# A two-layer hybrid decoder step on eight cores: the order of norm steps, sums and gate groups around the mixer's items

### What is the reference?

```python
xn = rms_norm(x, g[0]); proj = xn @ w_in
hb, hc, hh, u, gc, gr = jnp.split(proj, cuts, axis=-1)
ya, new_a = causal_dwconv(hc * hh, buf_a, conv_a_w)
y_conv = (hb * ya) @ w_conv_out
uc, new_b = causal_dwconv(u, buf_b, conv_b_w)
hseq, h_last = rg_lru(uc + conv_b_b, h0, ...)        # block-diagonal gates, then a scan
y_rnn = hseq @ w_rnn_out
z = jax.nn.sigmoid(gc) * y_conv + jax.nn.sigmoid(gr) * y_rnn
x = x + rms_norm(z @ w_mix_out, g[1])
x = x + rms_norm(cross_attend(rms_norm(x, g[2]), mk, mv, w_q_x, w_o_x), g[3])
gate, up = jnp.split(rms_norm(x, g[4]) @ w_ffn_in, 2, axis=-1)
x = x + rms_norm((jax.nn.silu(gate) * up) @ w_ffn_out, g[5])
```

### What was edited?

The order of the schedule is changed, and a few buffers with it. Ahead of the first items stand only tile 0's norm and the memory's; those of tile 1 and the sample become `left`. The gate matrices (`bd`) are loaded behind the first four weight blocks. Tile 3's first norm stands one gate group sooner. The sums of a norm lag by 3 steps for the sample too, and by 5 for tiles 1 and 3 at a pass's end. The numbers of left steps between items change by pass. In a second pass two more pairs of gate groups of the first tile stand ahead of the first `yr`. Norm sums at a pass's end stay out of banks 6 and 7. In attention one `pt` goes ahead of a `sc` and a `pn`. The sample has four square buffers, and its normalised scores lie in two unused tiles of `RS`.

```diff
--- before.py
+++ after.py
@@ -177,7 +177,7 @@
         self.T3 = sb("T3", [128, 3, TMPW])
         self.T7 = sb("T7", [128, (NTMP - 3) * TP + 4])
         self.sq = sb("sq", [128, 6, TP], BF16)
-        self.sqS = sb("sqS", [128, 2, TS], BF16)
+        self.sqS = sb("sqS", [128, 4, TS], BF16)
         self.ucb = sb("ucb", [128, 2, TP], BF16)
         self.wring = sb("wring", [128, NW, WBLK], BF16)
         self.sK = sb("sK", [128, NCH, NMEM], BF16)
@@ -233,14 +233,13 @@
         s = [("prologue",)]
         for t in (0, 1, SMP):
             s.append(("load0", t))
-        for t in (0, 1, SMP):
-            s += self.pre_steps(t, 0, 0)
+        s += self.pre_steps(0, 0, 0)
         s.append(("mem",))
         s += [("mT", 0), ("mT", 1)]
-        self.left = []
+        self.left = self.pre_steps(1, 0, 0) + self.pre_steps(SMP, 0, 0)
         self.hooks = []
         pre2, pre3 = self.pre_steps(2, 0, 0), self.pre_steps(3, 0, 0)
-        self.extra = [[("load0", 2)], pre2 + [("spill", 2, 0), ("load0", 3)], [], pre3 + [("spill", 3, 0)]]
+        self.extra = [[("load0", 2)], pre2 + [("spill", 2, 0), ("load0", 3)], pre3 + [("spill", 3, 0)], []]
         for l in range(DEPTH):
             for p, tiles in enumerate(((0, 1), (2, 3))):
                 s += self.pass_steps(l, p, tiles)
@@ -252,9 +251,10 @@
         out = []
         for c in range(NCH):
             out.append(("pre", t, l, n, c))
-            if c > 0:
-                out.append(("psq", t, l, n, c - 1))
-        out += [("psq", t, l, n, NCH - 1), ("prstd", t, l, n)]
+            if c >= LAG:
+                out.append(("psq", t, l, n, c - LAG))
+        out += [("psq", t, l, n, c) for c in range(NCH - LAG, NCH)]
+        out.append(("prstd", t, l, n))
         if n == 0:
             out += [("xnn", t, l, c) for c in range(NCH)]
         return out
@@ -263,7 +263,7 @@
 
         out = [("rstd", t, l, n)]
         last = n == 5 and l == DEPTH - 1
-        lag = 1 if t == SMP else LAG
+        lag = LAG if n < 5 or t == SMP or t % 2 == 0 else LAG + 2
         nl, nn = (l, n + 1) if n < 5 else (l + 1, 0)
         for c in range(NCH):
             out.append(("res", t, l, n, c))
@@ -359,16 +359,19 @@
                 s.append(("hsb", items[i - 3][0], l, items[i - 3][1]))
             if i < n:
                 s.append(("keep", items[i][0], l, items[i][1]))
-            s += self.take_left((14, 14, 20, 24)[i] if i < 4 else 7)
+            pace = (13, 12, 13, 12) if l == 0 and p == 0 else (13, 6, 8, 7) if p == 1 else (14, 6, 26, 16)
+            s += self.take_left(pace[i] if i < 4 else 7)
         s += self.take_left(99)
         s.append(("states", l, p))
         for cp in range(4):
             for t in early:
                 for c in (2 * cp, 2 * cp + 1):
-                    if (t, c) not in ((a, 0), (a, 1)):
+                    if t != a or c > (3 if p == 1 else 1):
                         s.append(("gg", t, l, c))
                 for c in (2 * cp, 2 * cp + 1):
                     s.append(("yc", t, l, c))
+                if p == 1 and t == a and cp == 0:
+                    s += [("gg", a, l, 2), ("gg", a, l, 3)]
                 for c in (2 * cp, 2 * cp + 1):
                     s.append(("yr", t, l, c))
                 if p == 1:
@@ -394,7 +397,7 @@
                     s.append(("pt", a, l, c // 2 - 2))
         if p == 0:
             self.hooks = [(l, i) for i in range(NSEQ_S + 3)]
-        s += [("pn", a, l, 3), ("sc", b, l, 0), ("pt", a, l, 2), ("sc", b, l, 1), ("pn", b, l, 0), ("pt", a, l, 3)]
+        s += [("pn", a, l, 3), ("sc", b, l, 0), ("pt", a, l, 2), ("pt", a, l, 3), ("sc", b, l, 1), ("pn", b, l, 0)]
         s += [("av", a, l, c) for c in range(4)]
         s += [("pn", b, l, 1), ("sc", b, l, 2)]
         s += [("av", a, l, c) for c in range(4, 8)]
@@ -474,7 +477,7 @@
         P = self.P = Places()
         banks = [("bank", i) for i in range(8)]
         sqs = [("sq", i) for i in range(6)]
-        sqss = [("sqS", i) for i in range(2)]
+        sqss = [("sqS", i) for i in range(4)]
         M = [("m", i) for i in range(NCH)]
         T = [("T", i) for i in range(NTMP)]
         item = 0
@@ -567,7 +570,8 @@
             elif k == "out":
                 _, t, l, n, c = step
                 if c == 0:
-                    P.rotate(("nb", t, l, n), "bank", banks, [("act_did", "ln", t, l, n)], pin=True)
+                    P.rotate(("nb", t, l, n), "bank", banks[:6] if n == 5 else banks, [("act_did", "ln", t, l, n)],
+                             pin=True)
                 P.rotate(("mb", t, l, n, c), "bank", banks, [("act_did", "sq", t, l, n, c)])
                 P.rotate(("sq", t, l, n, c), "sqS" if t == SMP else "sq", sqss if t == SMP else sqs,
                          [("pe_did", "sq", t, l, n, c)])
@@ -585,7 +589,7 @@
             elif k == "pre":
                 _, t, l, n, c = step
                 if c == 0:
-                    P.rotate(("nb", t, l, n), "bank", banks[:6] if mixing else banks, [("act_did", "ln", t, l, n)],
+                    P.rotate(("nb", t, l, n), "bank", banks[:6] if mixing or n == 0 else banks, [("act_did", "ln", t, l, n)],
                              pin=True)
                 P.rotate(("sq", t, l, n, c), "sqS" if t == SMP else "sq", sqss if t == SMP else sqs,
                          [("pe_did", "sq", t, l, n, c)])
@@ -653,7 +657,7 @@
                 P.take(("sstat", l, s), [("sstat", s % 2)], [("dve_did", "sp", l, s)])
             elif k == "sn":
                 _, l, s = step
-                P.take(("spn", l, s), [("spn",)], [("pe_did", "st", l, s)])
+                P.take(("spn", l, s), [("R", "S", 8), ("R", "S", 9)], [("pe_did", "st", l, s)])
             elif k == "st":
                 _, l, s = step
                 P.rotate(("stb", l, s), "bank", banks, [("act_did", "st", l, s)])
@@ -1077,7 +1081,7 @@
         return self.rsS.rearrange("p a t -> p (a t)")[:, 0:NMEM]
 
     def spn(self):
-        return self.spnb
+        return self.RS[:, 8:10, :].rearrange("p c t -> p (c t)")
 
     def act_do(self, ins, *event):
         ins.then_inc(*self.C.up("act_did", *event))
@@ -1533,7 +1537,6 @@
         for x in (self.carA, self.carB):
             self.pool_do(e.memset(x, 0.0), "car0", 0)
         e.dma_start(out=self.identb, in_=self.d["ident"]).then_inc(*self.C.up("ident_in", 0, by=16))
-        e.dma_start(out=self.bd, in_=self.d["bd"][0]).then_inc(*self.C.up("bd_in", 0, by=16))
         for idx, step in enumerate(self.schedule):
             k = step[0]
             if k == "halo":
@@ -1578,6 +1581,8 @@
                 pool.wait_ge("pe_did", "weights", j - NW)
             pool.eng.dma_start(out=self.wring[:, j % NW, :], in_=self.d["w"][self.loads[j]]).then_inc(
                 *self.C.up("w_in%d" % (j % NW), j, by=16))
+            if j == 3:
+                pool.eng.dma_start(out=self.bd, in_=self.d["bd"][0]).then_inc(*self.C.up("bd_in", 0, by=16))
             self.loaded += 1
 
     def pool_do(self, ins, *event):
@@ -1732,7 +1737,6 @@
     def build(self):
         nc = self.nc
         self.h0t = nc.alloc_sbuf_tensor("sb_h0t", [128, NSEQ_S], F32).ap()
-        self.spnb = nc.alloc_sbuf_tensor("sb_spn", [128, NMEM], BF16).ap()
         names = ["pe_did", "act_did", "dve_did", "pool_did", "vec_in", "ident_in", "mem_in", "m_out", "m_in", "bd_in",
                  "x_inA", "x_inB", "x_inS", "r_inA", "r_inB", "x_outA", "x_outB", "x_outS", "n_outA", "n_outB", "n_inA", "n_inB",
                  "st_in0", "st_in1", "st_in2", "st_out", "car_out", "k_in", "v_in"]
```

### Where does the old version spend its time?

One profiled execution on the slowest core, in us unless ns is written; L12 is line 12 of the kernel. 1 busy time (PEld: TensorE's weight loads), 2 busy tenths in 40 slices (PEclk: granted clock), 3 DMA queues, 4 the chain that ended last, 5 costly groups with the idle time before them and its releaser, 6 DMA issues.

```text
span 3194.9 us, 46396 instructions; the slowest of 8 cores (3141.5 to 3194.9 us)
## 1 busy us (share of the span) xinstructions
PE 2693.7 (84%) x14434; PEld 1296.6 (41%) x14696; DVE 1713.0 (54%) x3091; ACT 1702.1 (53%) x3289; POOL 329.1 (10%) x843
## 2 busy tenths in 40 slices
PE   5777977899978897899966879778998789779997
PEld 2333434344433343355533445333443334334443
DVE  5883337454288437465257843555635852646513
ACT  5885554543379655532247875554425975554121
POOL 1210000011111100000101100000111111000000
PEclk9888988999989999999988989999999999999887
DMA  6314532189942752145852224234997246313453
GB/s 139 54 27 109 132 81 46 27 138 162 174 128 55 130 96 44 27 86 111 173 119 67 54 58 77 37 58 69 146 174 187 53 82 123 53 27 54 67 97 88
DMA packets 80944, 290.04 MB, mean 91 GB/s; under 512 B 9664, under 2 KB 17984, under 8 KB 78016
## 3 DMA queue, kind: packets, MB, share of 16 engines
q0 software_dynamic: 62640, 227.60, 41.7%
q1 hardware_dynamic: 18064, 59.45, 5.5%
HBM read 485.44 MB, written 29.15 MB: 161 GB/s over the span
## 4 chain that ended last, share of the span: by engine, by line
PE 60%; ACT 13%; DVE 13%; issue 7%; DMA 5%; DVEq 0%; ACTq 0%; POOL 0%; SPq 0%; POOLq 0%
PE ps L811 38%; PE ps L910 10%; PE ps L897 6%; PE ps L823 3%; DVE sb_m L1458 2%; DMA sb_sK<-ck 2%; DMA sb_wring<-w 2%; DVE sb_T L1392 2%; DVE sb_T L1412 2%; ACT sb_m L1157 2%; ACT sb_m L1155 1%; PE ps L959 1%; DVE sb_xB L1471 1%; ACT sb_m L1178 1%; DMA sb_xB<-xp 1%
## 5 line engine op out<-in xcount | busy, mean ns | idle before, releaser
L811 PE MATMUL ps<-sb_xnA,sb_wring 128*128 128x512 bf16 x3116 | 753.3, 397 | 79.9 <-DMA sb_wring<-w 29.2
L811 PE MATMUL ps<-sb_xnB,sb_wring 128*128 128x512 bf16 x3130 | 724.6, 386 | 20.9 <-DVE sb_RA L1417 16.5
L811 PEld LDWEIGHTS ps<-sb_xnA,sb_wring 128*128 128x128 bf16 x3200 | 317.4, 101 | 477.0 <-issue 163.4
L811 PEld LDWEIGHTS ps<-sb_xnB,sb_wring 128*128 128x128 bf16 x3200 | 313.6, 99 | 402.7 <-issue 62.7
L1579 POOL DMA_DIRECT2D sb_wring<-w x368 | 194.8, 534 | 1962.3 <-PE ps L811 972.4
L1458 DVE SCALAR_TENSOR_TENSOR sb_m<-sb_m,sb_vec,sb_T 128x512 f32<-128x512 f32 x192 | 143.1, 745 | 383.2 <-ACT sb_T L1221 334.1
L1188 ACT COPY sb_m<-ps 128x512 f32<-128x512 f32 x192 | 112.5, 586 | 391.9 <-PE ps L910 245.0
L1074 ACT ACTIVATE sb_T<-sb_T 128x512 f32<-128x512 f32 (+1 forms) x220 | 124.3, 565 | 351.3 <-DVE sb_T L1519 350.9
L823 PE MATMUL ps<-sb_sq,sb_ones 128*128 128x512 bf16 x371 | 137.2, 408 | 147.7 <-ACT sb_sq L1199 99.0
L1522 DVE TENSOR_TENSOR sb_T<-ps,sb_T 128x512 f32<-128x512 f32 x176 | 121.6, 691 | 147.5 <-PE ps L811 140.4
L1392 DVE SCALAR_TENSOR_TENSOR sb_T<-sb_T,sb_vec 128x512 f32<-128x512 f32 (+1 forms) x240 | 159.7, 665 | 73.7 <-ACT sb_T L1130 57.0
(11 more groups left out here) (172 smaller groups left out, 3832.0 us busy)
## 6 DMA issues: line engine op xcount, KB each, us to landing
sb_wring<-w POOLq DMA_DIRECT2D x368, 512.0 KB, 8.0
sb_sK<-ck POOLq DMA_DIRECT2D x32, 512.0 KB, 12.6
sb_sV<-cv POOLq DMA_DIRECT2D x32, 512.0 KB, 10.1
sb_xA<-xp SPq DMA_DIRECT2D x2, 2048.0 KB, 10.6
sb_xB<-xp SPq DMA_DIRECT2D x2, 2048.0 KB, 19.1
sb_m<-xp SPq DMA_DIRECT2D x2, 2048.0 KB, 9.7
xscr<-sb_xA SPq DMA_DIRECT2D x8, 512.0 KB, 10.0
xscr<-sb_xB SPq DMA_DIRECT2D x8, 512.0 KB, 2.7
```

The costliest lines, as they stand in the source:

```text
L811: mm = pe.eng.matmul(bk[:, 0:T], w[:, k, half * 128:(half + 1) * 128], src[:, k, 0:T], start=(k == 0), stop=(k == NCH - 1))
```

### How long did it take before?

| what | value |
|---|---|
| time before, median of 3 | 3171.53 us (3168.87 to 3179.35) |
| the profiled execution | 3196.39 us, span 3194.9 us |
| TensorE busy | 2693.7 us, 84% |
| VectorE, ScalarE busy | 1713.0 us, 54%; 1702.1 us, 53% |
| TensorE waits for squares of `pre` (L1199), 512 wide | 99.0 us in 38 waits |
| TensorE waits for squares of `out` (L1190), 512 wide | 48.1 us in 34 waits |
| TensorE waits for squares of the sample's `pre` (L1199) | 34.5 us in 26 waits |
| TensorE waits for weight loads | 29.2 us in 12 waits |
| TensorE busy in 880 to 920 us | 25.83 us, granted clock 0.79 |
| TensorE busy in 1040 to 1080 us | 29.03 us, granted clock 0.87 |

### Faster or slower?

Faster: a run takes 0.69% less time than it did.

The changed kernel takes 3152.28 us in the median of 6 runs, against 3174.84 us of the kernel before in 6 runs of its own. The ratio is 0.9931, 95% interval 0.9914 to 0.9949: faster by 0.7%, some 22 us. Runs in which the cores of one die ran at a visibly lower clock and took longer are left out of the ratios, and such cores out of the one trace that has them.

A forecast was written before the change was run, and what follows sets the result against it. TensorE was taken to bound most of the kernel, but to wait for ScalarE's and VectorE's norms where the change acts. Terms 7 + 11 + 14 + 5 + 1 + 12 = 50 us, less a fifth, left 40: 3131 us, range 3098 to 3160.

The forecast's parts named there:

- The start: First items of the kernel: first product can move some 12 us forward, less moved squares and scalings on busy ScalarE; 7 us gained.
- the way to the other side: Moved norms load ScalarE and VectorE in their own stages, extra gate groups hold weight buffers: about 3190 us; slower given 0.07.
- Tile 3's norm sooner: At 432 us, before the mixer's output: one gate group earlier, products cover TensorE's 11.20 us wait; 11 us gained.
- The pass ends: Waits for squares at pass ends, covered by longer lags and sums spread over three items: 14, 5 and 1 us.
- The 14 us: Between 1648 and 1698 us: longer lags cover perhaps two thirds of three waits for squares, 22.2 us together.
- The 5 us at 880 to 920 us: Shorter tail at that pass end, from later and spread norm sums: 5 us gained.
- the 1 us at 2400 us: Pass end at 2400 us, where weights arrive late: only 1 us gained.
- More gate groups ahead of the first `yr`: End of items in each second pass: four more groups, about 7 us, fill TensorE's idle 11 to 14 us; 6 us twice.
- the fifth that it took off its sum of 50 us: Whole kernel: deduction from the summed gains for overlap and late weight blocks, with 40 us left.

### Why was the prediction right in direction and wrong in size?

Forecast were 3131 us (3098 to 3160), some 40 us less; measured were 3152 us, 22 us less (ratio 0.9931, 0.9914 to 0.9949). The direction held, and the time lies in the range, but the gain was little more than half of the 40 us. The main reason is one term with the wrong sign.

**The main cause.** The gain comes mostly from two places: norm sums that lag more, with the left norm steps spread otherwise over the items, at the ends of the passes; and tile 3's first norm one gate group sooner. With the lags and the numbers of steps put back as before, alone, the kernel took 1.0004 of the time before, so they carry 23 us; with tile 3's norm put back alone 0.9972, so it carries 13 us. Against them stands the start: with the norms of tile 1 and the sample ahead of the items again, as before, and all the rest of the change kept, the kernel took 0.9845 of the time before. So moving these norms between the items costs 27 us of what the others gain.

**The start, counted as 7 us gained: the step that failed.** The prediction said that the first product can move some 12 us forward and that only the moved squares and scalings, work on a busy ScalarE, would be paid. The first product did move, by 16 us (41.62 to 25.69 us). But each engine meets the steps in one order, and the moved steps came to stand behind gate steps, each of which takes ScalarE 7 us and itself begins only when the gate products are done: tile 1's Ln and Exp behind the first, the sample's squares behind the second, the sample's Ln and Exp behind the third. TensorE waited 13.33 us for tile 1's scaled tiles, 7.32 us for the sample's squares and 10.49 us for the sample's scaled tiles, where before it had no waits for norms in its first items, and the items ended 21 us later. That it is the order and not the amount of work was shown by only changing how many steps stand between the items, so that tile 1's norm is whole ahead of the first gate step and the sample's ahead of the second: those waits fell from 31.1 to 7.4 us and the kernel took 0.9853. Even then the items ended at 234.3 us, as before (234.8): the early start is worth nothing here. The prediction had named the norms between items as the way to the other side, but priced the engines' load and not their order.

**Tile 3's norm sooner, counted as 11 us: held,** 13 us measured. The mixer's output stage fell by 18 us, and the stage in front of it gave 2.7 us back. The wait was one for a transfer: the output's first eviction waited 11.85 us until the norm's result had been stored from the tiles that it needs.

**The pass ends, counted as 14 + 5 + 1 us: right in sum,** 23 us measured, but partly by luck. The 14 us were two thirds of three waits (22.2 us) at the end of layer 0. Tile 3's part is covered (1.08 us left of 7.00), the sample's is not (9.86 and 7.67 us, where 7.43 and 7.78 had been). By stages the first eight items there are 15.1 us shorter, and the others give 4.9 us back. The 5 us at 880 to 920 us came to 3.2 us, and the 1 us at 2400 us does not show (first four items 35.8 us with and without the change). The rest is made up by 7 us in front of the FFN, which were not counted and come of the sample's longer lag.

**More gate groups ahead of the first `yr`, counted as 6 us in each second pass: too large.** Without the extra groups the kernel took 0.9957, with an interval that overlaps that of the changed kernel (0.9931): they are worth 2 to 8 us together. In layer 0 they cover 7 of 8.0 us of the wait for the scan's copies, but take their own products out of the next stage, where waits for the sample's K and V loads rise from 1.9 to 5.9 us. The prediction took that stage to be TensorE's alone. Nor was the gap at the end of the items there to fill as it had been: the first gate group of the last pass now waits 9.47 us, since its turn brings it the bank of the last item's product, and TensorE is busy 25.00 us of 40 there against 26.36 before. This wait is in the traces with and without the extra groups; no run put the banks alone back, so its price is open.

**The order in attention, not counted.** One turn placed sooner shortens the stage by 1.9 to 3.5 us in each of the four passes, 11.0 us together. With the order put back alone the kernel took 0.9982 (0.9954 to 1.0009): 9 to 16 us, for which the prediction had no term. This and the fifth that it took off its sum of 50 us made up for a part of the start; that the time fell into the range is luck to that extent.

The parts do not add up exactly: 23 + 13 + 8 + 16 - 27 = 33 us by the ratios, 22 measured, with an uncertainty of 6 us or more on each. By the mean over the compared runs of the median core they are 24.3 + 13.8 + 2.4 + 8.8 - 24.3 = 25.0 us against 3154.8 - 3133.5 = 21.3 us, which is as close as they can be read. The two traces' own difference, 39 us by median cores, overstates the gain, since the profiled execution of before was some 16 us longer than its timed runs (3170.8 against 3154.8 us).

### What carries over to other kernels?

When all engines walk one list of steps, a step that is moved later costs what stands in front of it in the slowest of its queues, not only its own work: before moving a norm between items, follow its chain (squares, sums, Ln and Exp, scaling) and see whether any link comes to stand behind a step that waits for products. An earlier first product is no gain in itself; look at when the stage that follows ends, and what limits that. And price what looks like a minor swap too: a turn of attention probabilities moved by one block was worth 9 to 16 us, the gate groups that had a term of their own 2 to 8. Where buffers are handed out in turn, look up which one a moved step gets, and who still reads it.

### What did the runs show that was not expected?

With the gate matrices loaded later and the norms of tile 1 and the sample out of the way, the first products still waited for weights (1.57, 1.72 and 1.85 us, and up to 2.95 us with tile 1's norm whole ahead of the first gate step): in the first 28 us the DMA engines were busy 0.90 of the time at 235 GB/s in the changed kernel, so there the loads, not the norms, set the pace of the first item. And a head start of 16 us, with its norm waits mostly removed, ended within 1 us of the old moment after 24 items (234.3 against 234.8 us), and 2.8 us later than with the norms ahead and the rest of the change kept (231.5 us).
